# Weaving the column halves of output products, reordering the branch products, and running the second pair of memory heads beside an output product

**Profile.** How to read it: one execution, slowest core, us unless ns; L and a number is a source line. 1 busy time by engine, 2 the same in 40 slices (tenths; PEclk the granted TensorE clock), 3 DMA queues, 4 the chain that set the end, 5 groups by cost and what they waited for, 6 DMA issues and landing times.

```text
span 1203.5 us, 18368 instructions
## 1 busy us (share of the span) xinstructions
PE 1143.6 (95%) x7638; PEld 1026.9 (85%) x7638; DVE 708.4 (59%) x1071; ACT 562.4 (47%) x842; POOL 22.0 (2%) x43
## 2 busy tenths in 40 slices
PE   7989999979999998999999999999989989999996
PEld 6878878769999878999889878888977978999985
DVE  5677545856666546666655544455546546666653
ACT  5534565445444434544444624267343535444542
POOL 0030000000000000000000000000000000000000
PEclk9999999999999998999999999899999999999999
DMA  7534544535656653656657931233544415566562
GB/s 274 169 129 144 191 173 152 161 124 181 193 189 209 210 193 115 198 186 203 210 192 240 337 105 65 94 117 115 192 155 142 156 53 193 184 202 197 189 209 70
DMA packets 62077, 204.89 MB, mean 170 GB/s; under 512 B 7243, under 2 KB 14459, under 8 KB 61740
## 3 DMA queue, kind: packets, MB, share of 16 engines
q1 hardware_dynamic: 60572, 201.88, 50.8%
q10 hardware_dynamic: 1424, 1.85, 0.4%
HBM read 202.64 MB, written 3.16 MB: 171 GB/s over the span
## 4 chain that ended last, share of the span: by engine, by line
PE 87%; DVE 5%; ACT 4%; issue 2%; POOL 1%; DMA 1%; ACTq 0%; DVEq 0%; POOLq 0%
PE ps L748 13%; PE ps L750 13%; PE ps L749 13%; PE ps L756 13%; PE ps L759 13%; PE ps L758 13%; PE ps L1002 1%; DVE wlo L1594 1%; PE ps L776 1%; PE ps L954 1%; PE ps L916 1%; ACT junk L1259 1%; ACT m_Pb L1358 1%; PE ps L1131 1%; ACT whi L1238 1%
## 5 line engine op out<-in xcount | busy, mean ns | idle before, releaser
L1594 DVE TENSOR_TENSOR wlo<-raw,whi 128x1024 fp32r<-128x1024 f32 x360 | 429.9, 1216 | 231.6 <-ACT whi L1238 230.6
L1238 ACT ACTIVATE whi<-raw 128x1024 fp32r<-128x1024 f32 x360 | 365.2, 1049 | 166.1 <-PE ps L750 130.1
L756 PE MATMUL ps<-hT_hi,whi 128*128 128x256 f32 x1392 | 389.3, 280 | 6.1 <-DVE wlo L1594 6.1
L758 PE MATMUL ps<-hT_hi,wlo 128*128 128x256 f32 x1392 | 385.8, 277 | 0.0
L759 PE MATMUL ps<-hT_lo,whi 128*128 128x256 f32 x1392 | 385.6, 277 | 0.0
L756 PEld LDWEIGHTS ps<-hT_hi,whi 128*128 128x128 f32 x1392 | 262.3, 188 | 9.1 <-issue 7.2
L758 PEld LDWEIGHTS ps<-hT_hi,wlo 128*128 128x128 f32 x1392 | 262.0, 188 | 0.2
L759 PEld LDWEIGHTS ps<-hT_lo,whi 128*128 128x128 f32 x1392 | 262.0, 188 | 0.0
L748 PE MATMUL ps<-whi,hT_hi 128*128 128x512 f32 (+1 forms) x256 | 103.4, 404 | 0.8 <-DVE wlo L1594 0.8
L748 PE MATMUL ps<-whi,f_hid_hi 128*128 128x512 f32 x264 | 102.8, 389 | 0.0
L750 PE MATMUL ps<-whi,f_hid_lo 128*128 128x512 f32 x264 | 102.7, 389 | 0.0
(11 more groups left out here) (306 smaller groups left out, 1250.2 us busy)
## 6 DMA issues: line engine op xcount, KB each, us to landing
raw<-in_wflat SPq DMA_DIRECT2D x358, 512.0 KB, 4.0
wide<-scratch SPq DMA_DIRECT2D x1, 2048.0 KB, 11.8
m_w<-in_cmp_k_w SPq DMA_DIRECT2D x4, 512.0 KB, 6.9
m_w<-in_cmp_v_w SPq DMA_DIRECT2D x4, 512.0 KB, 7.9
m_alibi<-in_c_alibi SPq DMA_DIRECT2D x1, 1536.0 KB, 7.1
x<-in_x SPq DMA_DIRECT2D x2, 512.0 KB, 4.5
m_memx<-in_mem SPq DMA_DIRECT2D x1, 1024.0 KB, 5.3
m_rel<-wide SPq DMA_DIRECT2D x1, 1024.0 KB, 7.1
```

What stands on the lines that cost most here:

```text
L756: e.matmul(o, hi[:, k, c], xs.h(k0 + k), start=first and k == 0 and f % 2 == 0, stop=False, skip_group_check=True)
L758: e.matmul(o, lo[:, k, c], xs.h(k0 + k), start=False, stop=False, skip_group_check=True)
L1238: e.activation(whi[u % NSPL][:, 0:k * n], raw[u % NRAW][:, 0:k * n], ACT.Copy).then_inc(*w_hi.did(u))
L1594: e.tensor_tensor(wlo[u % NSPL][:, 0:k * n], r, h.bitcast(F32), ALU.subtract).then_inc(*w_lo.did(u))
```

**Starting point.**

| What | Before |
|---|---|
| Median of runs | 1205.42 us |
| Profiled execution: time / span | 1205.26 / 1203.5 us |
| TensorE matmul busy | 1143.6 us (95%) |
| VectorE busy | 708.4 us (59%) |
| ScalarE busy | 562.4 us (47%) |
| GpSimd busy | 22.0 us (2%) |
| Chain that ended last, on TensorE | 87% |
| Mean granted TensorE clock | 0.984 of full speed |
| Read from HBM | 202.64 MB |

**Computes.**

```python
# first block
ya = gla_mixer(...) @ w_branch_a          # 512 -> 1024
yb = pool_mixer(...) @ w_branch_b         # 512 -> 1024
yc = moba_mixer(...) @ w_branch_c         # 512 -> 1024
mixed = gs[:, :, 0] * ya + gs[:, :, 1] * yb + gs[:, :, 2] * yc
x = x + rmsnorm(mixed @ w_out, norm_mix_post)                 # "wo"
...
# second block
y = sigmoid(gate_a) * (o_nsa @ w_up_nsa) + sigmoid(gate_b) * (o_fox @ w_up_fox)
x = x + y @ mix_w_out                                         # "mo"
q = rmsnorm(x, mem_q_norm) @ mem_w_q                          # "cq", 4 heads of 256
o = softmax(q @ k.T) @ v                                      # two pairs of heads
x = x + o @ mem_w_o                                           # "co"
```

**Patch.** The nine branch and output products change order. The branch products run by column half (all three for columns 0 to 511, then all three for columns 512 to 1023). The output products `wo`, `mo` and `co` are woven: features 0 to 511 for both column halves, then features 512 to 1023 for both. The turning of `mixed`, `y`, `yc` and `onsa` becomes tasks of one step, taken after the next unit; the idle first step of several tasks goes. The second half of `mixed` is kept in other tiles than the first. Before `co`, only one step of the second pair of memory heads is taken instead of all that are left. The weights lie in HBM in the new order.

```diff
 def unit_plan():
+    units, chunks, at, held = [], {}, 0, []
     for name, weight, cols, rows in weight_chunks():
...
+        held.append([(name, k0, min(kt, rows // 128 - k0), n) for k0 in range(0, rows // 128, kt)])
+        if name in ("wo0", "mo0", "co0"):
+            continue
+        if len(held) == 2:
+            held = [a[i:i + 2] for i in (0, 2) for a in held]
...
 class Split:
+    def of(self, f, n):
+
+        hi, lo, first = self.second if self.second and f >= 4 else (self.hi, self.lo, self.first)
+        return hi[:, first + f:first + f + n, :], lo[:, first + f:first + f + n, :]
...
-THEN = {"fox": "sel", "sel": "win"}
+THEN = {"moba": "yc", "fox": "sel", "sel": "win"}
...
-    def residual(name, i, mid):
-        yield from product(f"{name}0", mid)
-        spawn(f"first{i}")
-        yield from product(f"{name}1")
+    def woven(name, then):
+
+        halves = [f"{name}0", f"{name}1"]
+        for j, n in ((j, n) for first in (0, 2) for n in halves for j in (first, first + 1)):
+            u = chunks[n][j]
+            yield from split_to(u + AHEAD)
+            yield "unit", n, j, u
+            yield from tick()
+            if j == 3:
+                yield "end", n, 0, 0
+                if n == halves[0] and then:
+                    spawn(then)
         yield from drain()
...
     for n in range(2):
-        yield from product(f"br0{n}")
-    yield from do("yc")
-    for n in range(2):
-        yield from product(f"br1{n}")
-    yield from product("br20")
-    spawn("mixed_first")
-    yield from product("br21")
-    yield from drain()
-    yield from product("wo0", {2: lambda: do("mixed_second")})
-    yield from product("wo1")
+        for i in range(3):
+            yield from product(f"br{i}{n}")
+        spawn(("mixed_first", "mixed_second")[n])
+    yield from woven("wo", None)
     yield from do("rms0")
...
-    yield from residual("f1dn", 3, {10: drain})
+    yield from product("f1dn0", {10: drain})
+    spawn("first3")
+    yield from product("f1dn1")
+    yield from drain()
...
-    for n in range(2):
-        yield from product(f"up1{n}")
+    yield from product("up10")
     yield from drain("cmp", "sel", "win")
-    yield from do("onsa")
+    spawn("onsa")
+    yield from product("up11")
     yield from product("up00")
     spawn("y_first")
     yield from product("up01")
     yield from drain()
-    yield from residual("mo", 5, {2: lambda: do("y_second")})
+    spawn("y_second")
+    yield from woven("mo", "first5")
     yield from product("cq0", {1: at_once("second5")})
     spawn("mem0")
     yield from product("cq1")
     spawn("mem1")
-    yield from drain(*[n for n in left if n != "mem1"])
-    yield from residual("co", 6, {2: drain})
+    yield from tick()
+    yield from woven("co", "first6")
...
-        parts["mixed"] = Split(br_hi, br_lo, 0, on_bank("mixed"))
+        parts["mixed"] = Split(hT_hi, hT_lo, 4, on_bank("mixed"), (br_hi, br_lo, 0))
...
             def first(i):
-                yield
                 for t in range(2):
                     q.wait_ge(*x_at(i, 0, t))
                 half(i, 0)
...
-            def mixed_first():
-                yield
-                mixed_half(0)
-
-            def y_first():
-                yield
-                y_half(0)
```

More of the change, by code:

```diff
@@ L1 @@
+import itertools
 from contextlib import ExitStack
@@ L53, in weight_chunks @@
         add(f"gt{n}", "w_in", _cols((3600 + 512 * n, 4112 + 512 * n)), D)
-    halves("br0", "w_branch_a", 512)
-    halves("br1", "w_branch_b", 512)
-    halves("br2", "w_branch_c", 512)
+    for n in range(2):
+        for i in range(3):
+            add(f"br{i}{n}", "w_branch_" + "abc"[i], _cols((512 * n, 512 * n + 512)), 512)
     halves("wo", "w_out", D)
@@ L83, in unit_plan @@
 def unit_plan():
-    units, chunks, at = [], {}, 0
+    units, chunks, at, held = [], {}, 0, []
     for name, weight, cols, rows in weight_chunks():
@@ L88, in unit_plan @@
         kt = min(rows // 128, max(1, UNIT // n))
[L89 to L92, removed]
+        held.append([(name, k0, min(kt, rows // 128 - k0), n) for k0 in range(0, rows // 128, kt)])
[3 more added lines that the diff above has]
+            held = [a[i:i + 2] for i in (0, 2) for a in held]
+        for name, k0, k, n in itertools.chain(*held):
+            chunks.setdefault(name, []).append(len(units))
             units.append((at, k, n, k0))
             at += 128 * k * n
-        chunks[name] = ids
+        held = []
     return units, chunks, at
@@ L243, with __init__ @@
 class Split:
-    def __init__(self, hi, lo, first, ready):
-        self.hi, self.lo, self.first, self.ready = hi, lo, first, ready
+    def __init__(self, hi, lo, first, ready, second=None):
+        self.hi, self.lo, self.first, self.ready, self.second = hi, lo, first, ready, second
+    def of(self, f, n):
+        hi, lo, first = self.second if self.second and f >= 4 else (self.hi, self.lo, self.first)
+        return hi[:, first + f:first + f + n, :], lo[:, first + f:first + f + n, :]
     def h(self, k):
-        return self.hi[:, self.first + k, :]
+        return self.of(k, 1)[0][:, 0, :]
     def l(self, k):
-        return self.lo[:, self.first + k, :]
+        return self.of(k, 1)[1][:, 0, :]
 PRODUCTS = {"qk": ("b", "n0"), "g1": ("s", "n0"), "gv": ("a", "n0"), "gr": ("a", "n0"), "pu": ("b", "n0"),
@@ L273 @@
 NORMS = ("norm_mix_pre", "norm_ffn_pre", "ffn1_norm_2", "mix_norm_2", "mem_kv_norm_2", "mem_q_norm_2", "ffn2_norm_2")
-STEPS = {"gla": 25, "pool": 5, "moba": 15, "fox": 13, "cmp": 9, "sel": 8, "win": 8, "mixed_first": 2, "rel": 8, "memory": 12, "w1": 17,
-         "gf_tokens": 2, "y_first": 2, "mem0": 4, "mem1": 4, "end_first": 2}
+STEPS = {"gla": 25, "pool": 5, "moba": 15, "fox": 13, "cmp": 9, "sel": 8, "win": 8, "mixed_first": 1, "mixed_second": 1, "yc": 1, "onsa": 1, "rel": 8, "memory": 12, "w1": 17,
+         "gf_tokens": 2, "y_first": 1, "y_second": 1, "mem0": 4, "mem1": 4, "end_first": 2}
 for _i in range(7):
@@ L279 @@
 for _i in (3, 5, 6):
-    STEPS[f"first{_i}"], STEPS[f"second{_i}"] = 2, 4
+    STEPS[f"first{_i}"], STEPS[f"second{_i}"] = 1, 4
 for _i in range(3):
@@ L662, in x_at, with once, task @@
             return ps.out(f"{SUMMED[i]}{n}", t) if i in SUMMED else x_new.at(i, n, t)
-        def group(tag, f, n=2):
-            return parts[tag].first + f, parts[tag].first + f + n
+        def once(work):
+            def task():
+                work()
+                yield from ()
+            return task
         def score_pairs(name, qb):
@@ L1217, in tensor @@
             run(q, unit=unit,
-                do={"half0_0": lambda: begin_half(0), "half0_1": lambda: begin_half(1), "yc": turn_yc,
-                    "mixed_second": lambda: mixed_half(1), "rms0": lambda: rms(1), "rms1": lambda: rms(2),
-                    "ofox": turn_ofox, "onsa": turn_onsa, "y_second": lambda: y_half(1)},
+                do={"half0_0": lambda: begin_half(0), "half0_1": lambda: begin_half(1),
+                    "rms0": lambda: rms(1), "rms1": lambda: rms(2),
+                    "ofox": turn_ofox},
                 tasks={"gla": gla, "pool": pool, "moba": moba, "fox": fox, "cmp": cmp, "sel": lambda: selected(0, "sel"),
@@ L1223, in tensor @@
                        "memory": memory, "gf_tokens": gf_tokens, "mem0": lambda: mem_heads(0),
-                       "mem1": lambda: mem_heads(1), "mixed_first": mixed_first, "y_first": y_first,
+                       "mem1": lambda: mem_heads(1), "mixed_first": once(lambda: mixed_half(0)),
+                       "mixed_second": once(lambda: mixed_half(1)), "yc": once(turn_yc), "onsa": once(turn_onsa),
+                       "y_first": once(lambda: y_half(0)), "y_second": once(lambda: y_half(1)),
                        "rest0": lambda: rest(0), "rest1": lambda: rest(1), "rest2": lambda: rest(2),
-                       "first3": lambda: first(3), "first5": lambda: first(5), "first6": lambda: first(6),
+                       "first3": once(lambda: first(3)), "first5": once(lambda: first(5)), "first6": once(lambda: first(6)),
                        "second3": lambda: second(3), "second5": lambda: second(5), "second6": lambda: second(6)})
@@ L1242, in upper @@
                     p2 = ps.tile("x", tag, f // 2)[:, :].rearrange("p (i t) -> p i t", i=2)
-                    a, b = group(tag, f)
+                    hi, _ = parts[tag].of(f, 2)
                     q.wait_ge(*ps.full("x", tag, f // 2))
                     if scale is None:
-                        e.activation(parts[tag].hi[:, a:b, :], p2, ACT.Copy).then_inc(*x_hi.did(tag, f // 2))
+                        e.activation(hi, p2, ACT.Copy).then_inc(*x_hi.did(tag, f // 2))
                     else:
                         q.wait_ge(*land["cols"].at())
-                        e.activation(parts[tag].hi[:, a, :], p2[:, 0, :], ACT.Identity, scale=col(scale, f))
-                        e.activation(parts[tag].hi[:, a + 1, :], p2[:, 1, :], ACT.Identity,
```

(28 more changed lines are left out.)

**Outcome.** Run time stayed within half a per cent, down by 0.42%.

The changed kernel took 1202.51 us (median of 20 runs, 1196.56 to 1208.83); the kernel before, run as often in turn with it, took 1208.07 us (1202.09 to 1215.05). The ratio is 0.9958, with a 95% interval of 0.9941 to 0.9975: faster by about 5.1 us (3.0 to 7.1); the medians themselves differ by 5.6 us. The change run once more, in turn with the kernel before and three others, gave 1201.21 us and 0.9945 (0.9922 to 0.9968). The forecast was 1196.4 us, with 1192.5 to 1200.5 as its range; the median lies 2.0 us above the upper end of that range.

The account below looks back on a forecast made before the run. TensorE was taken to bound the kernel. Waits of 8.3 us plus 2.8 us of restarts made 11.1 us; less 2.1 us given back, 9.0 us net: 1205.4 - 9.0 = 1196.4 us, range 1192.5 to 1200.5.

Parts of the forecast that it names:

- the base: Whole kernel: the time before the change, taken as 1205.4 us, from which the net gain of 9.0 us was subtracted.
- a term for restarts: At seven pauses expected to go: TensorE's restart after each costs 0.4 us beyond the wait, adding 2.8 us of gain.
- That TensorE bounds the kernel and only its pauses can be saved: Whole kernel: TensorE is busy 95% of the span; its matmuls stay the same, so only moments when it stands still count.
- Which waits go and which stay: Branches, output products, memory heads: 8.3 us of waits go; 1.9 us at the Fox features and 2.8 us for cqT stay.
- The early turns: Turned halves of `mixed` and `y`, one unit after the last product instead of two: 0.4 us lost on each of four.
- the norms behind the woven products: Norms whose first half is turned with one unit left instead of two: 0.5 us given back.
- VectorE falling behind, the way to a slower kernel: At four early turns TensorE waits 3 us each, plus 2 us for weights: 1208 us; chance of slower 0.03.

Follow-up runs that it names:

- the changed kernel with only the first block put back: The changed kernel with the branches, `mixed` and `wo` as in the kernel before; 1202.08 us against 1207.96, ratio 0.9943 (0.9925 to 0.9962).

**Why the prediction was right in kind and too high in size.**

The change makes the kernel faster because TensorE no longer stands still where a product used to start right after the last split of its own features, or where the second pair of memory heads ran with nothing beside it: 8.5 us of such waits are gone from its trace, and 1.8 us of new, shorter ones have come. That is the main cause, and three runs of single parts show it: with the branches and the first output product alone changed the ratio to before was 0.9973 (0.9951 to 0.9994), with the up products and the second output product alone 0.9973 (0.9954 to 0.9992), with the memory part alone (the second pair of memory heads beside a woven third output product) 0.9983 (0.9964 to 1.0002). The last of these holds 1: for that part the gain is read from the traces and not from the time. Together that is 0.7%, and the whole change measured 0.4% and 0.6% in two sets of runs (0.9958, 0.9941 to 0.9975; 0.9945, 0.9922 to 0.9968). With the traces of before and after compared at the same matmuls, the three places gained 1.8, 2.8 and 3.4 us up to the last FFN, and 0.7 us came back as it began: 7.3 us. A second trace of the changed kernel gives 7.1 us: there 72 matmuls of the first query product were 117.8 ns apart, as before the change, and 113.3 ns in the first trace.

The forecast was a gain of 9.0 us to 1196.4 us; the kernel took 1202.51 us, 2.0 us above the forecast's range. What put it there are the base, 2.7 us too low, and a term for restarts, about 2 us too high.

Point by point:

- That TensorE bounds the kernel and only its pauses can be saved: right. VectorE and ScalarE did the same work before and after (708.4 and 708.6 us, 562.4 and 563.5 us).
- Which waits go and which stay: right for all of them. The waits of 2.2 us for the lower part of the mixed branches, three of four for the lower parts of the attention features (3.5 us) and those of the second pair of heads (1.7 and 0.9 us, and one of 0.2 us that the forecast left out) are gone; that at the Fox features (1.9 us) and that for the last query product (2.8 us) stayed.
- The early turns cost 0.4 us each, and the norms behind the woven products 0.5 us in all: this was put too high for the turns and too low for the norms. The four turns waited 0.2 us each; the two for x waited 0.5 us each. In all that is 1.8 us of new waits, where 2.1 us was forecast.
- "At 0.4 us of restart for each of seven pauses I add 2.8 us": this step failed. The waits alone balance to 2.2 + 3.5 + 2.8 - 1.8 = 6.7 us, and the first trace gained 7.3 us (the second 7.1), so restarts are worth about 0.4 to 0.6 us. The new order has six new, short pauses, and each restarts TensorE too: eight turning matmuls for x that followed a wait took 1.06 us in the chain of waits, where the same eight took 0.87 us before without one (before, then after):

```profile
943.51 0.87 PE ps L776 x8
```

```profile
940.70 1.06 PE ps L796 x8
```

So a restart was counted for every pause that goes and for none that comes, and at twice its size: 0.19 us here, and 0.24 us for the first matmul of a product (0.47 us behind a wait, 0.23 us in a row). Eight that went less six that came, at about 0.2 us, is an estimated 0.4 to 0.8 us.
- The base of "1205.4 - 9.0": this failed too, and without it the result would lie in the range. The 1205.4 us are the median of three runs; twenty runs, with these three among them, gave 1208.07 us. The forecast moved by these 2.7 us is 1199.1 us, and the upper end of its range 1203.2 us. So of the 6.1 us between forecast and result 2.7 us are the base and 3.4 us the gain. Half of these 3.4 us (9.0 against 7.3 us) is in the terms: 2.2 us too much for restarts, less 0.2 us for the wait left out and 0.3 us given back too freely. The other half, 7.3 us by trace against 5.6 us by medians, is not shown to be an effect: 7.1 us is the edge of the first interval, and the second set, with 6.8 us by medians, holds 7.3 us in its interval (3.9 to 9.4 us).
- VectorE falling behind, the way to a slower kernel: it did not happen. The early turns waited 0.2 us each, not 3 us.

The single pair of profiled executions would have misled. It differs by 1.1 us only, because in the changed kernel's trace the gate and up products of the last FFN took 4.3 us longer, their matmuls 117.8 ns from start to start and not 113.3 ns, at full granted clock and with no wait. The memory part alone showed the same 4.3 us in its trace, so it looked like a cost of that part. It isn't: the changed kernel traced a second time had the slow spacing in the first and second FFN and the full one in the last, the changed kernel with only the first block put back had the full spacing in all three FFNs, and one with small matmuls added to the last FFN had it slow in the second. The slow spacing came in 5 of the 30 FFNs of the ten traces, at about 4.3 us each. The runs of one program spread over 12 us; how much of that is the spacing was not measured. Whether the change makes it more or less frequent can't be said from so few.

The rest of the missing gain in that pair was there before any changed line: at the start, 14 to 22 us, the granted clock was full before and 0.79 after, and TensorE got through 72 and 58 matmuls.

```profile
14.00:22.00 8.00, 8.00 (x72) 8.00 (x71) 5.53 (x11) 6.33 (x13) 0.91 (x2) 1.00 0.61 203
```

```profile
14.00:22.00 8.00, 8.00 (x58) 8.00 (x57) 5.25 (x11) 5.83 (x12) 0.90 (x2) 0.79 0.61 193
```

That put the second of them 2.1 us behind by the 60th matmul. It is 2.5 us behind where the branches begin; from there -1.8, -0.6 (stages that were not changed), -2.8, -3.4, +0.7 and +4.3 us bring it to 1.1 us ahead. TensorE's busy time grew by 5.7 us because the same matmuls took longer, in these two stretches above all.

**What to carry to other kernels.**

Where a product's own features come last from another engine, let something that doesn't need them run in between: other column halves on the features that are ready, or the turn of the next half. A step that overlaps needs room behind it as well; letting the second pair of heads run beside an output product that is not woven saved 1.0 us of 3.4 us by the traces and no time that could be measured (ratio 1.0, 0.9975 to 1.0025). When pauses are traded, price the ones that come just as the ones that go, restart included: about 0.2 us each here.

For a change of half a per cent, align two traces by the same instruction and read each stage by itself, and take a second trace before a difference in a stage that the change doesn't touch is called an effect. And take the base of a forecast from as many runs as the forecast's range is narrow.

**What the runs showed of the hardware that was not expected.**

In the gate and up products (128x128 weights, 256 columns, each matmul with its own weight load) TensorE has two spacings at the same granted clock of 1.00 (2.4 GHz): 113.3 ns and 117.8 ns from start to start. Whichever held after the norm's small matmuls held for all 959 matmuls up to the end of those products. The spacing could change where small matmuls came between: in six of ten traces the last FFN had 117.8 ns ahead of the norm's four matmuls and 113.3 ns behind them, in two it kept 117.8 ns. The weight loads were busy all the time in both (8.00 of 8.00 us). In the same program the spacing differed from execution to execution, so it is set by something the program doesn't fix; what that is, no run here shows.

The Trainium skill, "TensorE: Matmul & The Clock Gate", section "Back-to-back issue gap", says that in a stream of weight loads and matmuls both set the spacing, and gives columns over 2.4 GHz plus 2.5 ns for a matmul taken alone. By that page 256 columns would be an estimated 109.2 ns. The traces here show 113.3 or 117.8 ns, so for this stream the measured figures count, and they lie above the page's figure for the lone matmul.
